# Scaling token tiles before a plain transpose, and quartering the first two weight tiles, in the head of a hybrid transformer block

## The chip, the cores and the metric

The kernel runs on one core of a Trainium2 chip. The metric is the device time of one execution in microseconds (us). A core has five engines with queues of their own: TensorE (PE in the profile, its weight loads PEld), VectorE (DVE), ScalarE (ACT), GpSimd (POOL) and SyncE (SP, which here only issues transfers). They wait for each other through semaphores.

## The reference

One layer, 1024 tokens of width 1024, float32:

```python
hn = rms_norm(x, attn_norm)                       # x * rsqrt(mean(x*x) + 1e-6) * gain
proj = hn @ w_in                                  # one projection for three head groups
x = x + concat(gated_delta_net(proj), multi_scale_pool(proj), latent_attention(proj)) @ w_out
hf = rms_norm(x, ffn_norm)
gate, up = split(hf @ w_gate_up)
x = x + (silu(gate) * up) @ w_down
```

The change touches only `hn` and the first columns of `proj`: 40 narrow columns (decay and beta inputs of the delta rule, and the shared rope key), and the first 128 of the query latents.

## The kernel before

The projection is computed with features on partitions: `proj` transposed, in tiles of 128 columns of `w_in` by 1024 tokens. Each float32 operand is split in a high part of reduced precision (float32r) and the rest, a low part; a product is high x high + high x low + low x high, summed in PSUM over 8 slices of 128 (KT). So `hn` is needed transposed and split, as `act_hi` and `act_lo`, 128 x 8 x 1024 each.

The head of the program makes these from 8 token tiles (TT) of 128 x 1024, one after another, t = 0 to 7:

- SP loads x tiles 0 to 3 into the four `raw` buffers of the weights, then the narrow columns of `w_in` (`small_raw`, short pieces of 32 and 128 bytes), waits until ScalarE's small transfers have landed (`rows_loaded`: convolution weights, norm weights, positions), and loads x tiles 4 to 7. Weight tiles come after that, in `load_in_tile`, when the turn of an x tile has freed a buffer.
- ScalarE squares tile t with a row sum (L1281), three tiles ahead. POOL makes the factor rsqrt(mean + eps), `rstd`, in two small operations (L1105, L1106), and writes a diagonal matrix of it, `x_diag` (L1109).
- TensorE turns the tile: `turn_x` (L2157) multiplies each of 8 blocks of 128 x 128 by the diagonal, which transposes and scales at once. A pair of PSUM banks holds the result, two pairs alternate.
- VectorE takes it out of PSUM into `stage`, multiplied by the norm weight of each feature (`x_gain`, L1605). The norm weights are columns here (`cols`), turned by TensorE from rows in `turn_rows`.
- ScalarE writes the high part from `stage` (L1297), VectorE the low part (`x_low`, L1612).

The first two weight tiles are done in this head, between the turns: tile 0 holds the narrow columns (high and low part side by side, 80 rows; `w_hi[0]`), tile 1 the first latent columns. Each is computed in two halves of 512 tokens: `small_half` and `early_gemm` (L2199, L2166). Their ends are `gemm_done` 1 and 2. After them come 8 small transposes of the narrow result (L2235), for which VectorE must have copied it out of PSUM (`smallT`, L1707), and the remaining 20 weight tiles as full products of 1024 tokens (`gemm`, L2190).

Two more pieces stand in this stretch of the queues. After its last low part VectorE computes the arguments of the rotary sines (13 small operations, L1673 to L1689); ScalarE takes their sine (L1305). After that ScalarE's queue holds the high split of weight tile 2 (L1302, waits for `gemm_done` 1), and VectorE's its low split (L1631) and the copy `smallT`. TensorE's first full tile waits for both.

The order within each engine is the order of the program text; nothing is reordered.

## Time and profile before

| | us |
|---|---|
| three runs | 1194.84, 1198.63, 1200.91 (median 1198.63) |
| the profiled execution | 1196.36 |
| its span, first to last instruction | 1194.4 |
| TensorE busy | 1182.5 (99%) |
| VectorE busy | 812.9 (68%) |
| ScalarE busy | 444.7 (37%) |
| POOL busy | 391.2 (33%) |

The profiled execution took 1196.36 us, of which 1194.4 lie between its first and last instruction; it lies 2.3 us under the median of the runs. Times in the rows below count from the span's start. The granted clock is given as a share of TensorE's full speed of 2.4 GHz. Matmuls overlap: the time between the starts of two is what one costs, and the duration shown is longer.

### The profile page before, as it was taken

How to read it: one execution, taken by the hardware profiler on the slowest of the kernel's cores; microseconds unless marked ns; L12 is line 12 of the kernel's file. 1: busy time of each engine (PE TensorE's matmuls, PEld its weight loads, DVE VectorE, ACT ScalarE, POOL GpSimd, SP SyncE). 2: the span in 40 equal slices, each digit the busy share in tenths (PEclk: the TensorE clock that was granted, in tenths of full speed). 3: DMA queues.
4: the chain of work that ended last, by engine and by line, in shares of the span. 5: the costliest groups of instructions: out<-in, count | busy, mean ns of one | idle time of the engine just before them, and what ended most of it. 6: DMA issues, size and time to landing. Idle time of an engine off the chain costs nothing.

```text
span 1194.4 us, 16504 instructions
## 1 busy us (share of the span) xinstructions
PE 1182.5 (99%) x6051; PEld 978.5 (82%) x6051; DVE 812.9 (68%) x1242; ACT 444.7 (37%) x777; POOL 391.2 (33%) x359
## 2 busy tenths in 40 slices
PE   9999999999999999999999999999999999999998
PEld 8888878887788888888788888888888888888886
DVE  6547777997778764447655656656565587868686
ACT  6222222432333332355433333333333353535242
POOL 6001111450221221024456565665665346000000
PEclk9999999999999999999999999999999999999999
DMA  8411344673575210424246666554684369565544
GB/s 253 139 36 36 102 121 122 191 242 102 146 243 155 72 49 1 159 88 124 63 154 212 206 194 204 185 176 143 210 308 141 114 207 312 174 198 172 174 143 164
DMA packets 197761, 186.15 MB, mean 156 GB/s; under 512 B 24269, under 2 KB 153699, under 8 KB 197682
## 3 DMA queue, kind: packets, MB, share of 16 engines
q1 hardware_dynamic: 197494, 185.05, 49.1%
q8 instruction: 48, 0.79, 0.3%
q14 instruction: 31, 0.25, 0.1%
q10 hardware_dynamic: 188, 0.06, 0.0%
HBM read 126.75 MB, written 57.26 MB: 154 GB/s over the span
## 4 chain that ended last, share of the span: by engine, by line
PE 49%; DMA 1%; DVE 1%; issue 1%; POOL 0%; SPq 0%; ACT 0%; ACTq 0%; POOLq 0%; DVEq 0%
PE ps L2573 33%; PE ps L2578 15%; DMA w_pair<-hidden 1%; DVE x L2132 0%; DMA d_pair_0A<-hidden 0%; DVE dop L2054 0%; DMA hidden_sums<-hid_sum 0%; SPq L923 0%; POOL hid_sum L1225 0%; DVE wop_lo L2048 0%; POOL hid_prev L1220 0%; POOL hid_prev L1222 0%; ACT hT L1539 0%; PE ps L2510 0%; ACT dop L1517 0%
## 5 line engine op out<-in xcount | busy, mean ns | idle before, releaser
L2573 PE MATMUL ps<-xop,wop_hi 128*128 128x512 f32 x1232 | 380.9, 390 | 2.3 <-issue 2.3
L2573 PEld LDWEIGHTS ps<-xop,wop_hi 128*128 128x128 f32 x1232 | 231.8, 188 | 51.1 <-issue 2.7
L2573 PE MATMUL ps<-xop,wop_lo 128*128 128x512 f32 x616 | 240.3, 390 | 0.0
L2578 PE MATMUL ps<-dop,wop_hi 128*128 128x512 f32 x440 | 136.2, 391 | 1.3 <-DVE x L2132 1.3
L2573 PEld LDWEIGHTS ps<-xop,wop_lo 128*128 128x128 f32 x616 | 116.0, 188 | 24.2
L2048 DVE TENSOR_TENSOR wop_lo<-w_sumS,wop_hi 128x512 fp32r<-128x512 f32 (+1 forms) x104 | 85.7, 826 | 66.2 <-ACT wop_hi L1509 66.2
L2048 DVE TENSOR_TENSOR wop_lo<-w_pair,wop_hi 128x512 fp32r<-128x512 f32 (+1 forms) x76 | 83.5, 1100 | 35.0 <-ACT wop_hi L1509 35.0
L2132 DVE TENSOR_TENSOR x<-x,ps 128x512 f32<-128x512 f32 x112 | 76.6, 684 | 41.7 <-PE ps L2578 41.6
L2190 PE MATMUL ps<-act_hi,w_hi 128*128 128x512 f32 x320 | 100.7, 396 | 0.2 <-DVE stage L1761 0.2
L2578 PEld LDWEIGHTS ps<-dop,wop_hi 128*128 128x128 f32 x440 | 81.8, 188 | 20.8 <-issue 2.1
L2190 PE MATMUL ps<-act_lo,w_hi 128*128 128x512 f32 x320 | 98.7, 390 | 0.0
L2190 PE MATMUL ps<-act_hi,w_lo 128*128 128x512 f32 x320 | 98.6, 389 | 0.0
L2578 PE MATMUL ps<-dop,wop_lo 128*128 128x512 f32 x220 | 85.7, 389 | 0.0
L1509 ACT ACTIVATE wop_hi<-w_sumS 128x512 fp32r<-128x512 f32 (+1 forms) x104 | 63.3, 609 | 57.7 <-PE ps L2573 44.6
L2190 PEld LDWEIGHTS ps<-act_lo,w_hi 128*128 128x128 f32 x320 | 60.1, 188 | 12.8
L2190 PEld LDWEIGHTS ps<-act_hi,w_lo 128*128 128x128 f32 x320 | 60.1, 188 | 12.7
L1509 ACT ACTIVATE wop_hi<-w_pair 128x512 fp32r<-128x512 f32 (+1 forms) x76 | 46.4, 611 | 60.4 <-PE ps L2573 48.0
L2190 PEld LDWEIGHTS ps<-act_hi,w_hi 128*128 128x128 f32 x320 | 58.7, 188 | 12.2 <-issue 0.9
L1631 DVE TENSOR_TENSOR w_lo<-raw,w_hi 128x1024 fp32r<-128x1024 f32 x20 | 26.1, 1306 | 50.1 <-ACT w_hi L1302 50.0
L1207 POOL TENSOR_TENSOR w_sumS<-w_pair 128x512 f32<-128x512 f32 (+1 forms) x26 | 33.4, 1284 | 68.1 <-DVE wop_lo L2048 61.0
L1196 POOL TENSOR_TENSOR w_sumS<-w_pair,w_sumS 128x512 f32<-128x512 f32 (+1 forms) x26 | 35.9, 1380 | 43.3 <-DVE wop_lo L2048 33.9
L2578 PEld LDWEIGHTS ps<-dop,wop_lo 128*128 128x128 f32 x220 | 41.3, 188 | 8.6
(354 smaller groups left out, 2154.6 us busy)
## 6 DMA issues: line engine op xcount, KB each, us to landing
w_pair<-in_w_gate_up SPq DMA_DIRECT2D x44, 512.0 KB, 5.3
hidden<-up SPq DMA_DIRECT2D x22, 512.0 KB, 2.9
wd_rows<-in_w_down SPq DMA_DIRECT2D x22, 512.0 KB, 5.2
raw<-in_w_in SPq DMA_DIRECT2D x21, 512.0 KB, 4.5
wd_raw<-down_sums SPq DMA_DIRECT2D x12, 768.0 KB, 7.6
down_sums<-wd_rows SPq DMA_DIRECT2D x33, 256.0 KB, 2.6
wd_raw<-in_w_down SPq DMA_DIRECT2D x9, 768.0 KB, 8.0
qkv_kept<-qkv_st SPq DMA_DIRECT2D x12, 512.0 KB, 5.3
```

The costliest lines, as they stand in the source:

```text
L1196: pool.tensor_tensor(w_sum["S4"][:, 0:kh, :], w_pair[n % 2][0][:, kh:2 * kh, :], w_sum["S2"][:, 0:kh, :], ALU.subtract).then_inc(sums_read ...
L1207: pool.tensor_tensor(s1, a21, a22, ALU.add).then_inc(sums_ready, 1)
L1509: act.activation(wop_hi[q % RING][:, 0:kh, :], src, ACT.Copy).then_inc(wop_high, 1)
L1631: dve.tensor_tensor(w_lo[slot][:, :, :], raw[rawslot][:, :, :], w_hi[slot][:, :, :].bitcast(f32), ALU.subtract).then_inc(raw_used, 1)
L2048: dve.tensor_tensor(wop_lo[q % RING][:, 0:kh, :], src, wop_hi[q % RING][:, 0:kh, :].bitcast(f32), ALU.subtract).then_inc(wop_ready, 1)
L2132: dve.tensor_tensor(part, part, bank, ALU.add).then_inc(added, 1)
L2190: last = pe.matmul(ps[0:rows, pair + h, :], w[:, k, 0:rows], a[:, k, h * BANK:(h + 1) * BANK], start=(k == 0 and w is whi and a is a_hi), ...
L2573: last = pe.matmul(ps[:, bank, :].rearrange("p (t n) -> p t n", n=P), w[:, k, :], a[:, k, :, :], start=(p in ("P1", "P2", "P7") and k == 0 ...
L2578: last = pe.matmul(ps[:, bank, :], w[:, k, :], a[:, k, :], start=(p in ("P1", "P2", "P7") and k == 0 and w is wop_hi[s] and a is hi), stop ...
```

## The change

- x tiles 0 to 3 no longer lie in the weight buffers, so weight tiles don't wait for turns. SP loads x0, x1, the narrow columns, x2, x3, weight tile 1, x4 to x7, with no wait between. The constants wait for the norm row.
- The norm weight is loaded as a row, broadcast to all 128 partitions (512 KB in SBUF), first in ScalarE's queue of transfers.
- VectorE scales each token tile in place before the turn: x times factor (one per token) times the norm row, in one instruction with two tensor operands (`x_scale`). The diagonal matrix and its POOL operation are gone, and so is `x_gain`.
- TensorE turns the scaled tile by transposes with the identity. ScalarE writes the high part straight from PSUM, and VectorE the low part from PSUM and the high part; a PSUM pair is free when its low part is done (`h_ready`) and no longer after `x_gain`.
- ScalarE squares two tiles ahead, where it was three.
- The first two weight tiles are computed in quarters of 256 tokens, in a written order between the turns.

```diff
     kr_sq = sgT[:, 3, 576:832].rearrange("p (t n) -> p t n", t=TT)
     assert KT * SMALL <= 320
     x_sq = prep[:, 0, :]
-    x_diag = [prep[:, 1 + s, 0:P] for s in range(2)]
-    x_in = [raw[t][:, :, :].rearrange("p k n -> p (k n)") for t in range(RAW)] + [cT[:, j, :] for j in range(2)] + [x_six[:, :], pz[:, 0, :]]
-    C_CONV, C_ATTN, C_FFN, C_QA, C_KVA, C_GDN, C_POOL, C_POS, C_QK = 0, 48, 56, 64, 66, 67, 68, 70, 78
+    x_gain_row = prep[:, 2, :]
+    x_in = [sgT[:, j, :] for j in range(3)] + [prep[:, 1, :]] + [cT[:, j, :] for j in range(2)] + [x_six[:, :], pz[:, 0, :]]
+    C_CONV, C_FFN, C_QA, C_KVA, C_GDN, C_POOL, C_POS, C_QK = 0, 48, 56, 58, 59, 60, 62, 70
 
     ctx = ExitStack()
...
@@ -666,17 +670,11 @@
 
         @block.sync
         def _(sp):
-            for t in range(RAW):
+            def load_x(t):
                 sp.dma_start(x_in[t], x[0, t * P:(t + 1) * P, :]).then_inc(x_here(t)[0], 16)
 
-            sp.dma_start(small_raw[:, :, 0:2 * GDN_HEADS], w_in_v[:, :, OFF_A:OFF_POOL]).then_inc(small_loaded, 16)
-            sp.dma_start(small_raw[:, :, 2 * GDN_HEADS:SMALL],
-                         w_in_v[:, :, OFF_KR:OFF_KR + ROPE]).then_inc(small_loaded, 16)
-            sp.wait_ge(rows_loaded, 8 * 16)
-            for t in range(RAW, TT):
-                sp.dma_start(x_in[t], x[0, t * P:(t + 1) * P, :]).then_inc(x_here(t)[0], 16)
-
             def load_constants():
+                sp.wait_ge(prep_loaded, 16)
                 sp.dma_start(ab_rows[:, 0, :], a_log[0].partition_broadcast(P)).then_inc(prep_loaded, 16)
                 sp.dma_start(ab_rows[:, 1, :], dt_bias[0].partition_broadcast(P)).then_inc(prep_loaded, 16)
...
@@ -693,9 +691,7 @@
 
             def load_in_tile(m, s):
 
-                if m <= RAW:
-                    sp.wait_ge(x_turned, m % RAW + 1)
-                else:
+                if m > RAW:
                     sp.wait_ge(raw_used, m - RAW + 1)
                 sp.dma_start(raw[s][:, :, :], w_in_v[:, :, ds(proj_col(m), P)]).then_inc(x_loaded[s], 16)
 
...
@@ -752,9 +748,20 @@
                 sp.dma_start(e_d[c, :, :, :], pE[b][:, :, :]).then_inc(prep_kept[b], 16)
                 sp.dma_start(a_d[c, :, :, :], pA[b][:, :, :]).then_inc(prep_kept[b], 16)
 
+            for t in range(2):
+                load_x(t)
+            sp.dma_start(small_raw[:, :, 0:2 * GDN_HEADS], w_in_v[:, :, OFF_A:OFF_POOL]).then_inc(small_loaded, 16)
+            sp.dma_start(small_raw[:, :, 2 * GDN_HEADS:SMALL],
+                         w_in_v[:, :, OFF_KR:OFF_KR + ROPE]).then_inc(small_loaded, 16)
+            for t in range(2, RAW):
+                load_x(t)
+            load_in_tile(1, 1)
+            for t in range(RAW, TT):
+                load_x(t)
+
             KEEP_LAG, QK_LAG = 7, 6
             for m in range(1, IN_ALL + KEEP_LAG):
-                if m < IN_ALL:
+                if 1 < m < IN_ALL:
                     load_in_tile(m, m % RAW)
                 if m == 2:
...
@@ -1103,11 +1110,7 @@
             for t in range(TT):
                 pool.wait_ge(x_sumsq, t + 1)
                 link(pool.tensor_scalar(meansq[:, t:t + 1], ssq[:, t:t + 1], 1.0 / D_MODEL, EPS, ALU.mult, ALU.add))
-                link(pool.tensor_tensor(rstd[:, t:t + 1], meansq[:, t:t + 1], half_neg[:, 0:1], ALU.pow))
-                if t >= 2:
-                    pool.wait_ge(x_turned, t - 1)
-                pool.tensor_tensor(x_diag[t % 2], ident[:, :], rstd[:, t:t + 1].broadcast_to([P, P]),
-                                   ALU.mult).then_inc(diag_ready, 1)
+                pool.tensor_tensor(rstd[:, t:t + 1], meansq[:, t:t + 1], half_neg[:, 0:1], ALU.pow).then_inc(x_rstd, 1)
 
 
...
@@ -1264,13 +1267,13 @@
         def _(act):
             link = Chain(act, act_chain)
 
+            act.dma_start(x_gain_row, attn_norm[0].partition_broadcast(P)).then_inc(prep_loaded, 16)
             act.dma_start(rows[0:48, :], conv_w[0].rearrange("j (f p) -> (j f) p", p=P)).then_inc(rows_loaded, 16)
...
@@ -1281,21 +1284,20 @@
                 act.activation(x_sq, x_in[t], ACT.Square,
                                accum_out=ssq[:, t:t + 1]).then_inc(x_sumsq, 1)
 
-            AHEAD = 3
+            AHEAD = 2
             for t in range(AHEAD):
                 x_square(t)
             for t in range(TT):
                 if t + AHEAD < TT:
                     x_square(t + AHEAD)
-                if t == 2:
+                act.wait_ge(x_turned, t + 1)
+                act.activation(act_hi[:, :, tile_cols(t)], x_turned_view(t), ACT.Copy).then_inc(x_high, 1)
+                if t == 0:
                     act.wait_ge(small_loaded, 2 * 16)
                     act.activation(w_hi[0][:, :, 0:SMALL], small_raw, ACT.Copy).then_inc(hi_split, 1)
-                if t == 5:
+                if t == 1:
                     act.wait_ge(x_loaded[1], loaded_count(1))
                     act.activation(w_hi[1][:, :, :], raw[1][:, :, :], ACT.Copy).then_inc(hi_split, 1)
-                act.wait_ge(bank_pair_free, t + 1)
-                act.activation(act_hi[:, :, tile_cols(t)], stage[t % 2][:, :].rearrange("p (k n) -> p k n", k=KT),
-                               ACT.Copy).then_inc(stage_read, 1)
             def split_hi(m, slot, rawslot, rnd):
...
@@ -1591,40 +1593,35 @@
             link = Chain(dve, dve_chain)
 
 
-            dve.wait_ge(rows_loaded, 8 * 16)
-            dve.tensor_copy(pos_f, pos_i[0:TT, :]).then_inc(mid_dve.sem, 1)
-            dve.wait_ge(mid_pe.sem, mid_pe.after("cols"))
-            link(dve.tensor_copy(cols[:, 0:C_POS + TT], ps[:, 3, 0:C_POS + TT]))
-
-            def x_gain(t):
-
-                dve.wait_ge(x_turned, t + 1)
+            def x_scale(t):
+                dve.wait_ge(x_rstd, t + 1)
+                dve.scalar_tensor_tensor(x_in[t], x_in[t], rstd[:, t:t + 1], x_gain_row, ALU.mult, ALU.mult).then_inc(x_scaled, 1)
+
+            def x_low(t):
+                dve.wait_ge(x_high, t + 1)
+                dve.tensor_tensor(act_lo[:, :, tile_cols(t)], x_turned_view(t), act_hi[:, :, tile_cols(t)].bitcast(f32),
+                                  ALU.subtract).then_inc(h_ready, 1)
+
+            dve.wait_ge(prep_loaded, 16)
+            for t in range(TT):
+                x_scale(t)
                 if t >= 2:
-                    dve.wait_ge(h_ready, t - 1)
-                pair = 4 + (t % 2) * 2
-                dve.tensor_tensor(stage[t % 2][:, :].rearrange("p (k n) -> p k n", k=KT),
-                                  ps[:, pair:pair + 2, :].rearrange("p a (k n) -> p (a k) n", n=P),
-                                  cols[:, C_ATTN:C_ATTN + KT].unsqueeze(2).broadcast_to([P, KT, P]),
-                                  ALU.mult).then_inc(bank_pair_free, 1)
-
-            def x_low(t):
-                dve.wait_ge(stage_read, t + 1)
-                dve.tensor_tensor(act_lo[:, :, tile_cols(t)], stage[t % 2][:, :].rearrange("p (k n) -> p k n", k=KT),
-                                  act_hi[:, :, tile_cols(t)].bitcast(f32), ALU.subtract).then_inc(h_ready, 1)
-
-            for t in range(TT):
-                x_gain(t)
-                if t >= 1:
-                    x_low(t - 1)
-                if t == 3:
+                    x_low(t - 2)
+                if t == 2:
                     dve.wait_ge(hi_split, 1)
                     dve.tensor_tensor(w_hi[0][:, :, SMALL:2 * SMALL], small_raw, w_hi[0][:, :, 0:SMALL].bitcast(f32),
                                       ALU.subtract).then_inc(raw_used, 1)
-                if t == 5:
+                    dve.wait_ge(rows_loaded, 7 * 16)
+                    dve.tensor_copy(pos_f, pos_i[0:TT, :]).then_inc(mid_dve.sem, 1)
+                if t == 3:
                     dve.wait_ge(hi_split, 2)
                     dve.tensor_tensor(w_lo[1][:, :, :], raw[1][:, :, :], w_hi[1][:, :, :].bitcast(f32),
                                       ALU.subtract).then_inc(raw_used, 1)
-            x_low(TT - 1)
+                if t == 4:
+                    dve.wait_ge(mid_pe.sem, mid_pe.after("cols"))
+                    link(dve.tensor_copy(cols[:, 0:C_POS + TT], ps[:, 3, 0:C_POS + TT]))
+            for t in range(TT - 2, TT):
+                x_low(t)
 
             def split_lo(m, slot, rawslot):
...
@@ -2150,28 +2148,13 @@
                 pe.transpose(ps[:, 3, C_POS:C_POS + TT], pos_f, ident[0:TT, 0:TT]).then_inc(mid_pe.sem, 1)
 
             def turn_x(t):
-                pe.wait_ge(diag_ready, t + 1)
+                pe.wait_ge(x_scaled, t + 1)
                 if t >= 2:
-                    pe.wait_ge(bank_pair_free, t - 1)
+                    pe.wait_ge(h_ready, t - 1)
                 for k in range(KT):
-                    last = pe.matmul(ps[:, 4 + (t % 2) * 2 + k // 4, (k % 4) * P:(k % 4 + 1) * P],
-                                     x_in[t][:, k * P:(k + 1) * P], x_diag[t % 2], start=True, stop=True)
+                    last = pe.transpose(ps[:, 4 + (t % 2) * 2 + k // 4, (k % 4) * P:(k % 4 + 1) * P],
+                                        x_in[t][:, k * P:(k + 1) * P], ident[:, :])
...
 
 
-            def small_half(a, first, last):
+            HALF_BANK = BANK // 2
+
+            def quarter(m, q, parts, first, last):
+                rows = 2 * SMALL if m == 0 else P
+                at = slice(q % 2 * HALF_BANK, (q % 2 + 1) * HALF_BANK)
                 for k in range(KT):
-                    pe.matmul(ps[0:2 * SMALL, 0, :], w_hi[0][:, k, 0:2 * SMALL], a[:, k, 0:BANK],
-                              start=(first and k == 0), stop=(last and k == KT - 1), skip_group_check=True)
-
+                    for n, (w, a) in enumerate(parts):
+                        op = pe.matmul(ps[0:rows, 2 * m + q // 2, at], w[:, k, 0:rows], a[:, k, q * HALF_BANK:(q + 1) * HALF_BANK],
+                                       start=(first and q % 2 == 0 and k == 0 and n == 0),
+                                       stop=(last and k == KT - 1 and n == len(parts) - 1), skip_group_check=True)
+                return op
+
+            def narrow_high(q):
+                pe.wait_ge(x_high, 2 * q + 2)
+                return quarter(0, q, ((w_hi[0], act_hi),), True, False)
+
+            def narrow_low(q):
+                pe.wait_ge(h_ready, 2 * q + 2)
+                return quarter(0, q, ((w_hi[0], act_lo),), False, True)
+
+            def first_tile_quarter(q):
+                return quarter(1, q, ((w_hi[1], act_hi), (w_hi[1], act_lo), (w_lo[1], act_hi)), True, True)
+
+            for t in range(3):
+                turn_x(t)
             pe.wait_ge(raw_used, 1)
-            pe.wait_ge(stage_read, TT // 2)
-            small_half(act_hi, True, False)
-            turn_x(TT - 2)
-            pe.wait_ge(h_ready, TT // 2)
-            small_half(act_lo, False, True)
-            turn_x(TT - 1)
+            narrow_high(0)
+            turn_x(3)
+            turn_rows()
+            narrow_low(0)
             pe.wait_ge(raw_used, 2)
-            early_gemm(1, 0, range(KT))
-            pe.wait_ge(h_ready, TT)
-            early_gemm(0, 1, range(KT)).then_inc(gemm_done, 1)
-            early_gemm(1, 1, range(KT)).then_inc(gemm_done, 1)
+            first_tile_quarter(0)
+            turn_x(4)
+            narrow_high(1)
+            narrow_low(1)
+            turn_x(5)
+            first_tile_quarter(1)
+            turn_x(6)
+            narrow_high(2)
+            narrow_low(2)
+            turn_x(7)
+            first_tile_quarter(2)
+            narrow_high(3)
+            narrow_low(3).then_inc(gemm_done, 1)
+            first_tile_quarter(3).then_inc(gemm_done, 1)
 
             def latent_sums(t):
                 for k in (0, 2):
```

Semaphore counts elsewhere are renumbered; the sine arguments and everything behind the head stay as they are.

## Rows read from the trace of the kernel before

**Rows 1.** The page: busy time of each engine, share of the span, instructions.
```profile
PE 1182.5 (99%) x6051; PEld 978.5 (82%) x6051; DVE 812.9 (68%) x1242; ACT 444.7 (37%) x777; POOL 391.2 (33%) x359
```
**Rows 2.** Waits of the first 75 us: total, times, longest.
```profile
PE ps L2157 <- DVE stage L1605: 0.7, 2, 0.4
```
**Rows 3.** Timeline of TensorE in the head: start, duration, instruction, count.
```profile
9.95 5.62 PE L2157 MATMUL ps<-prep,raw 128*128 128x128 f32 x48
...
25.68 1.95 PE L2157 MATMUL ps<-prep,pz 128*128 128x128 f32 x16
...
41.88 0.39 PE L2166 MATMUL ps<-act_hi,w_lo 128*128 128x512 f32 x1
42.12 0.72 PE L2235 MATMUL ps<-ident,prep 80*128 80x80 f32 x8
42.63 0.70 PE L2190 MATMUL ps<-act_hi,w_hi 128*128 128x512 f32 x2
```
**Rows 4.** Timeline of VectorE in the head.
```profile
16.96 1.23 DVE L1605 TENSOR_TENSOR stage<-ps,cols 128x1024 f32<-128x1024 f32 x1
18.10 1.22 DVE L1612 TENSOR_TENSOR act_lo<-stage,act_hi 128x1024 fp32r<-128x1024 f32 x1
19.23 0.48 DVE L1621 TENSOR_TENSOR w_hi<-sgT,w_hi 128x320 fp32r<-128x320 f32 x1
...
31.54 0.29 DVE L1673 TENSOR_TENSOR prep<-cols,prep 128x128 f32<-128x128 f32 x1
...
35.72 0.29 DVE L1689 TENSOR_SCALAR prep<-prep 128x256 f32<-128x256 f32 x1
...
39.17 1.22 DVE L1707 COPY prep<-ps 80x1024 f32<-80x1024 f32 x1
```
**Rows 5.** Timeline of ScalarE in the head.
```profile
5.07 1.06 ACT L1281 ACTIVATE prep<-raw 128x1024 f32<-128x1024 f32 x1
...
36.05 0.42 ACT L1305 ACTIVATE trig<-prep 128x256 f32<-128x256 f32 x1 [4.38 <-DVE prep L1689]
36.87 1.06 ACT L1302 ACTIVATE w_hi<-raw 128x1024 fp32r<-128x1024 f32 x1 [0.40 <-PE ps L2166]
```
**Rows 6.** Timeline of POOL: factor and diagonal of the first tile.
```profile
6.31 0.19 POOL L1105 TENSOR_SCALAR meansq<-ssq 128x1 f32<-128x1 f32 x1 [2.08 <-ACT prep L1281]
6.59 0.55 POOL L1106 TENSOR_TENSOR rstd<-meansq,half_neg 128x1 f32<-128x1 f32 x1
7.22 0.40 POOL L1109 TENSOR_TENSOR prep<-ident,rstd 128x128 f32<-128x128 f32 x1
```
**Rows 7.** Timeline of TensorE at a later turn, made of transposes.
```profile
560.11 1.09 PE L2510 MATMUL ps<-ident,hT 128*128 128x128 f32 x8 [0.56 <-ACT hT L1539]
560.96 0.70 PE L2573 MATMUL ps<-xop,wop_hi 128*128 128x512 f32 x2
```
**Rows 8.** TensorE, 275.9 to 276.6 us: timeline, then the 256-column group.
```profile
275.99 0.64 PE L2302 MATMUL ps<-kh,qh 105*128 105x512 f32 x3
276.46 0.40 PE L2190 MATMUL ps<-act_hi,w_hi 128*128 128x512 f32 x1
L2302 PE MATMUL ps<-kh,qh 105*128 105x256 f32 x2 | 0.4, 280 | 0.0
```
**Rows 9.** Groups by form: busy us, mean ns, idle before.
```profile
L1739 DVE SCALAR_TENSOR_TENSOR pz<-sgT 64x1023 f32<-64x1023 f32 x1 | 1.2, 1218 | 0.0
```
**Rows 10.** Transfers: issue time, then size and us to landing, then a window.
```profile
3.21 1.40 SPq L673 DMA_DIRECT2D sgT<-in_w_in  x1
sgT<-in_w_in SPq DMA_DIRECT2D x1, 128.0 KB, 6.5
3.75:5.63 1.88, 1.88 (x11) 1.88 (x10) 0.00 (x0) 1.84 (x2) 0.48 (x15) 1.00 1.02 405
```
**Rows 11.** Windows at a stall: us, busy by engine, PEclk, DMA, GB/s.
```profile
569.39:571.71 2.32, 0.00 (x1) 0.02 (x1) 2.32 (x4) 1.75 (x4) 0.47 (x1) 1.00 0.00 0
572.38:575.79 3.41, 3.41 (x10) 2.66 (x9) 2.84 (x5) 0.00 (x0) 0.42 (x1) 0.50 0.02 5
```

More of the change, by code:

```diff
@@ L264, in xop @@
         return xop_26[:, :, j - 2, low, :, :].rearrange("p t k n -> p k t n")
[L266 removed]
+    rows = prep[0:62, 3, 0:P]
     pos_i = nc.alloc_sbuf_tensor_at("pos_i", [P, P], i32, offset=R2 + 4 * SEQ * 4)
@@ L1747, in conv @@
                 feature = QKV_ORDER[f]
-                dve.wait_ge(stage_read if f < 2 else qkv_silu, TT if f < 2 else f - 1)
+                if f >= 2:
+                    dve.wait_ge(qkv_silu, f - 1)
                 src, dst = pair_of(m), stage[m % 2]
@@ L2152, in turn_x @@
             def turn_x(t):
-                pe.wait_ge(diag_ready, t + 1)
+                pe.wait_ge(x_scaled, t + 1)
                 if t >= 2:
-                    pe.wait_ge(bank_pair_free, t - 1)
+                    pe.wait_ge(h_ready, t - 1)
                 for k in range(KT):
-                    last = pe.matmul(ps[:, 4 + (t % 2) * 2 + k // 4, (k % 4) * P:(k % 4 + 1) * P],
-                                     x_in[t][:, k * P:(k + 1) * P], x_diag[t % 2], start=True, stop=True)
+                    last = pe.transpose(ps[:, 4 + (t % 2) * 2 + k // 4, (k % 4) * P:(k % 4 + 1) * P],
+                                        x_in[t][:, k * P:(k + 1) * P], ident[:, :])
                 last.then_inc(x_turned, 1)
-            def early_gemm(m, h, ks):
-                rows = 2 * SMALL if m == 0 else P
-                parts = ((w_hi[m], act_hi), (w_hi[m], act_lo)) + (((w_lo[m], act_hi),) if m else ())
-                for k in ks:
-                    for n, (w, a) in enumerate(parts):
-                        last = pe.matmul(ps[0:rows, 2 * m + h, :], w[:, k, 0:rows], a[:, k, h * BANK:(h + 1) * BANK],
-                                         start=(k == 0 and n == 0), stop=(k == KT - 1 and n == len(parts) - 1),
-                                         skip_group_check=True)
-                return last
-            for t in range(TT - 2):
-                turn_x(t)
-                if t == 0:
-                    turn_rows()
             def gemm(whi, wlo, a_hi, a_lo, pair, kts, signal, rows=P, tail=None, middle=None):
```

41 lines of the change are left out of this document (21 added, 20 removed).

## The prediction

> **What bounds the kernel now.** I read the page's busy times first: TensorE is busy 99% of the span [rows 1], so a gain must shorten TensorE's own work or its start. The change touches only the head of the program, the part ahead of the first full-width weight tile. In the list of waits TensorE's idle time in that head is two short stalls of 0.7 us together [rows 2]. The timeline then shows what fills the head. Three diagonal products of x tiles (48 instructions, two for each of 24 products) take 5.62 us, so a tile costs 1.87 us and eight cost 15.0 us [rows 3]. The last turn starts at 25.68; from its end at about 27.5 to 42.1 the engine has 14.6 us of products of the first two weight tiles without a pause (the last starts at 41.88). At 42.12 the eight small turns start and at 42.63 the first full-width tile [rows 3]. After that TensorE hardly stops, so I measure the change by one number: **when TensorE restarts at those small turns, now 42.12.** A shift of it passes to the end one for one.
>
> What else must be done by 42.12 is a chain that the products cover today. behind VectorE's last low part the sine arguments run from 31.54 to 36.01 (4.47 us); ScalarE's sine ends at 36.47; its next weight split starts at 36.87, behind the products, and takes 1.06; VectorE's copy of the narrow result ends at 40.39 [rows 4, 5]. It has 1.7 us to spare at its end, and 0.4 us between sine and split.
>
> **What is removed.** Each turn becomes eight transposes. The trace has that form: eight start at 560.11 and the next matmul starts at 560.96, 0.85 us [rows 7]. So TensorE saves 8 x (1.87 - 0.85) = 8.2 us. POOL loses eight small products; they lay beside other work and I cost them at nothing: without that cover they would be 0.4 us a tile [rows 6]. VectorE exchanges a gain out of PSUM (pitch 1.14 us, start to start [rows 4]) for a scale-and-gain of two SBUF operands. The nearest form, over 1023 columns on 64 partitions, takes 1218 ns [rows 9], the same as the operation removed, so I take 1.14 again. The Trainium skill (Vector Engine (DVE) Microarchitecture Reference, Points that are easy to get wrong) says that this kind of instruction with two SBUF sources that aren't bf16 runs at half rate. The row disagrees; if the rule held, it would be some 1.1 us more for each tile, and its time stands with the rivals.
>
> **What is added on TensorE.** The two weight tiles are now computed by quarters of 256 columns: 160 products where there were 80 of 512. One row shows the size: a 512 and two 256-column products start at 275.99 and the next work at 276.46 [rows 8]. Less 0.23 for the 512 (the gap from 41.88 to 42.12 [rows 3]), a 256-column product takes 0.12 us with its own weight load. Eight are 0.96, twenty-four 2.88, all 160 are 19.2, against 80 x 0.23 = 18.4 now: 0.8 us more. Bounds: 0.107 if only columns counted, 0.19 if each had to wait for its weight load; the row decides for 0.12. TensorE's own work in the head falls by 7.4 us. The question is whether it can be fed.
>
> **What is moved in the queues.** The narrow columns of the first weights (short pieces) now go ahead of x tile 2, and a 512 KB broadcast of the norm row runs on ScalarE's queue beside x tile 0. So when x2 lands, the bytes moved are one gain row, three x tiles and the narrow columns: the same as four x tiles and the narrow columns now. Those are down at 3.21 + 6.5 = 9.7 us [rows 10]. I take 9.7 for x2. Below: 8.4, if the short pieces cost only their bytes at 405 GB/s (512 KB in 1.3 us [rows 10]). Above: 11.5, if broadcast or pieces run slower by one such tile and a half. The waits that SP loses only bring weight tiles 2 to 4 forward; they are not late now. The constants wait for the gain row, which lands long before they are used. The transfers of rows and positions go behind the gain row; they are first used on VectorE at about 15.
>
> **The new chain.** ScalarE's queue has the square of tile 2 ahead of the first high part, and VectorE has scale 2 ahead of low part 0, and TensorE's turn 2 waits for low part 0. So x2's arrival holds all three.
> - From an arrival to a usable factor: square at 5.07, factor done at 6.59 + 0.55 = 7.14 [rows 5, 6], 2.1 us, with hand-overs 2.3. Scale 2 starts at 9.7 + 2.3 = 12.0.
> - VectorE then does scale 2, low 0, the narrow split (0.48, about 0.4 start to start), a small copy (0.2, an estimate from the 0.29 us operations [rows 4]), scale 3 and low 1: 4 x 1.14 + 0.6 + 0.1 = 5.3. Turn 3 may start at 17.3.
> - TensorE from there is back to back: turn 3 (0.85), the turned rows (0.3, estimate), narrow low part 0 (0.96), first tile quarter 0 (2.88), turn 4, two narrow parts, turn 5, quarter 1, turn 6, two narrow parts, turn 7. That is 5 x 0.85 + 0.3 + 5 x 0.96 + 2 x 2.88 = 15.1, with turn 7's tail 0.2: turn 7 ends at 32.6.
> - Then high part 7 on ScalarE (1.06), low part 7 (1.14), sine arguments (4.47), sine (0.42), weight split high (1.06) and low (1.14), copy of the narrow result (1.22): 10.5, and seven hand-overs of some 0.06: 10.9 [rows 4, 5]. TensorE restarts at 43.5.
>
> Behind turn 7 TensorE has only 2.88 + 0.96 + 0.96 + 2.88 = 7.7 us left, where it had 14.6. So it stands for about 3 us at the end of the head, on a chain that today is covered. The head gets **43.5 - 42.1 = 1.4 us longer** though TensorE does 7 us less.
>
> One more price. At 569.39 TensorE stood for 2.3 us, worked 0.7 us, and then the granted clock was 0.50, the 1.2 GHz level, for 3.41 us, in which it started 10 matmuls at half rate: 1.7 us lost [rows 11]. The new stall of 3 us at the end of the head is longer, and a second one of some 2.7 us stands ahead of turn 2 (turn 1 ends at about 11.8, low 0 at 14.4). I count one such fall as likely. The sum is 1.4 + 1.7 = 3.1 us: 1196.36 + 3.1 = 1199.5 against the profiled execution's own time. The median of the three runs is 2.3 us above that execution (1198.63), which would make it 1201.7; I predict 1201, the upper of the two rounded towards the lower. Without any fall the first sum is 1197.8.
>
> **Rivals.**
> - *Slower by over 0.5%, the clock stays low through the head.* With 1 us transposes and gaps, TensorE does little between 8 and 17 us, and the fall may come before turn 3 and last two or three times 3.41 us, until the quarters have run for a while, and once more at the end. From turn 3 every half-rate stretch lies on the chain: 1.7 us each. Two in the head and one at the end give 1.4 + 5.1 = 6.5 us, 1203 (1205 on the median); three in the head give 8.2. It decides if the low clock reaches beyond about 19.5. For it: the 2.3 us row. Against it: in no row do transposes stand alone, and in the head now the clock is whole. The Trainium skill (TensorE: Matmul & The Clock Gate, PE-mode transpose) says that transposes don't bring the full clock; no run here shows it. Chance 0.23.
> - *Faster.* If x2 lands by 8.3, scale 2 follows scale 1 directly; scale 0 can't start before 7.2 (the square starts at 5.07 behind a table load). Low 1 then ends at 14.7 to 15.7 and the restart falls to 40.9 to 41.9: 1195 to 1196. A gain over 0.5% (6 us) needs a restart by 36. TensorE's own work alone (9.4 + 6.8 + 0.3 + 19.2 = 35.7) would give that, but VectorE's doesn't: 16 operations at 1.14 and 2.1 us of splits from 8.2 on end at 28.5, and 8.5 us of sine and split follow, 37.0. Chance of a small gain 0.16, of one over 0.5% 0.07, for a cover that I don't see.
> - *The scale runs at half rate.* The chain to low 1 gets 2 to 3 us longer, the rest of VectorE's list holds the later turns, the restart comes at about 48: 1196.4 + 6.2, 1203, slower. The row speaks against it: 0.03.
> - *Each 256-column product waits for its weight load.* 0.19 us each: some 8 us, 1205. The row speaks against it: 0.02.
>
> **How the numbers follow.** The forecast (restart between 42.2 and 45.5, with one fall or none) has 0.49; its own range is 1197 to 1204. Under half a per cent, 6 us, is about what a measurement of this kernel can't tell from no change. Within it lie the forecast and the small gains: 0.49 + 0.16 = 0.65. Slower: 0.23 + 0.03 + 0.02 = 0.28. Faster: 0.07. The range for 8 in 10 goes from 1195 (small gains) to 1208 (three half-rate stretches on the median).
>
> **What the new profile would show.** Eight transposes in 0.85 us; scale operations of 1.22 us; pairs of 256-column products 0.12 apart; square 2 waiting for x2 until about 9.7; turn 2 waiting for VectorE; turn 7 ending near 32.6; sine arguments starting near 35 with TensorE idle for 3 us ahead of the small turns, which start near 44 to 46; granted clock of 0.5 after that stall, perhaps before quarter 0. The prediction is wrong if the small turns start before 41 (the chain behind turn 7 is shorter or turn 7 is earlier), if they start after 47 (clock, half rate), or if stages behind the head move by themselves.

## The result and the profile after

The changed kernel takes 1201.69 us (median of 20 runs, 1198.88 to 1205.38), the kernel before 1197.12 us in the same series (20 runs, 1194.18 to 1207.97). The ratio is 1.0031, 95% interval [1.0016, 1.0045]: 0.31% of 1197.1 is 3.7 us slower, with bounds of 1.9 and 5.4; the two medians lie 4.6 us apart. Either lies within half a per cent, and the forecast was 1201. The profiled execution (1198.97 us) is the second shortest of the 20, with a mean granted clock of 0.999 where the 20 have a median of 0.9945. Its span is 1197.2 us, 2.8 longer than before.

The page's busy times, as in [rows 1]:

```profile
PE 1176.2 (98%) x6067; PEld 977.2 (82%) x6067; DVE 814.5 (68%) x1242; ACT 444.6 (37%) x777; POOL 384.5 (32%) x351
```

TensorE is busy 6.3 us less, and the kernel is slower. The page counts the whole program, with one half-clock stretch in either profile. From the first turn to the small turns alone TensorE was busy 33.6 us (window 7.80 to 42.12) and is now 28.6 (9.00 to 45.28): 5.0 us less. The waits of the first 75 us show what became of that:

```profile
PE ps L2246 <- DVE prep L1704: 3.1, 1, 3.1
PE ps L2155 <- DVE act_lo L1602: 2.7, 1, 2.7
PE ps L2155 <- DVE sgT L1598: 2.6, 2, 1.7
```

Before, this list held 0.7 us [rows 2]. Now TensorE waits for the first scaled tiles (L1598), at turn 2 for low part 0 (L1602), and ahead of the small turns for VectorE's copy of the narrow result (L1704). The timeline of TensorE in the head, as in [rows 3]:

```profile
10.02 1.07 PE L2155 MATMUL ps<-ident,sgT 128*128 128x128 f32 x8 [1.71 <-DVE sgT L1598]
...
15.70 1.08 PE L2155 MATMUL ps<-ident,sgT 128*128 128x128 f32 x8 [2.67 <-DVE act_lo L1602]
16.52 1.97 PE L2187 MATMUL ps<-act_hi,w_hi 128*80 128x256 f32 x8
18.55 1.78 PE L2155 MATMUL ps<-ident,prep 128*128 128x128 f32 x8
...
20.61 1.16 PE L2187 MATMUL ps<-act_lo,w_hi 128*80 128x256 f32 x8
...
24.48 1.04 PE L2155 MATMUL ps<-ident,cT 128*128 128x128 f32 x8
25.27 1.16 PE L2187 MATMUL ps<-act_hi,w_hi 128*80 128x256 f32 x8
26.27 1.07 PE L2187 MATMUL ps<-act_lo,w_hi 128*80 128x256 f32 x8
27.18 1.03 PE L2155 MATMUL ps<-ident,cT 128*128 128x128 f32 x8
...
33.62 1.03 PE L2155 MATMUL ps<-ident,pz 128*128 128x128 f32 x8
...
45.28 0.77 PE L2246 MATMUL ps<-ident,prep 80*128 80x80 f32 x8 [3.06 <-DVE prep L1704]
```

The last turn starts 7.9 us later than before (33.62 against 25.68), although each turn is 1 us shorter. The small turns start at 45.28, where they started at 42.12: 3.16 us later. The narrow part at 16.52 and turn 3 at 18.55 are drawn out: 1.97 and 1.78 us, where the same forms take 1.16 and 1.03 a few rows down. The window of that stretch has the reason (us, busy by engine, PEclk, DMA share, GB/s):

```profile
16.62:20.03 3.41, 3.35 (x17) 3.00 (x16) 3.41 (x4) 2.72 (x5) 1.35 (x3) 0.50 1.06 363
```

The granted clock is 0.50, the 1.2 GHz level, for 3.41 us, right behind the 2.67 us wait ahead of turn 2. The chain behind turn 7 stands on VectorE and ScalarE, as in [rows 4, 5]:

```profile
35.75 1.22 DVE L1602 TENSOR_TENSOR act_lo<-ps,act_hi 128x1024 fp32r<-128x1024 f32 x1 [1.48 <-ACT act_hi L1294]
36.90 0.28 DVE L1670 TENSOR_TENSOR prep<-cols,prep 128x128 f32<-128x128 f32 x1
...
41.07 0.29 DVE L1686 TENSOR_SCALAR prep<-prep 128x256 f32<-128x256 f32 x1
42.87 1.23 DVE L1628 TENSOR_TENSOR w_lo<-raw,w_hi 128x1024 fp32r<-128x1024 f32 x1 [1.50 <-ACT w_hi L1304]
44.01 1.21 DVE L1704 COPY prep<-ps 80x1024 f32<-80x1024 f32 x1
```
```profile
34.69 1.03 ACT L1294 ACTIVATE act_hi<-ps 128x1024 fp32r<-128x1024 f32 x1 [1.67 <-PE ps L2155]
...
41.40 0.42 ACT L1307 ACTIVATE trig<-prep 128x256 f32<-128x256 f32 x1 [4.38 <-DVE prep L1686]
41.73 1.99 ACT L1304 ACTIVATE w_hi<-raw 128x1024 fp32r<-128x1024 f32 x2
```

High part 7, low part 7, 4.46 us of sine arguments, sine, split of weight tile 2, copy, and only then the small turns: from turn 7's end at 34.65 that is 10.63 us, and the last product of the first tile starts at 41.94.

### The profile page after: what moved, and what is told of

Same layout as the page of the kernel before. It is cut to its first block, busy times and chain, and to the rows that moved or that the text cites. A ratio compares the mean times of both kernels' runs of the same rounds, so it can differ in the third digit from the quotient of the medians.

```text
span 1197.2 us, 16517 instructions
## 1 busy us (share of the span) xinstructions
PE 1176.2 (98%) x6067; PEld 977.2 (82%) x6067; DVE 814.5 (68%) x1242; ACT 444.6 (37%) x777; POOL 384.5 (32%) x351
## 4 chain that ended last, share of the span: by engine, by line
PE 52%; issue 0%; ACT 0%; DVE 0%
PE ps L2584 35%; PE ps L2589 18%; ACT hT L1541 0%; PE ps L2521 0%; DVE x L2130 0%
## 5 line engine op out<-in xcount | busy, mean ns | idle before, releaser
L1199 POOL TENSOR_TENSOR w_sumS<-w_pair,w_sumS 128x512 f32<-128x512 f32 (+1 forms) x26 | 35.8, 1378 | 43.7 <-DVE wop_lo L2046 34.3
```

Source lines behind the costliest of these rows:

```text
L1199: pool.tensor_tensor(w_sum["S4"][:, 0:kh, :], w_pair[n % 2][0][:, kh:2 * kh, :], w_sum["S2"][:, 0:kh, :], ALU.subtract).then_inc(sums_read ...
```

## The experiments

All kernels but the last are the changed kernel with one edit or a few, or none. My theory: the loss is the chain behind turn 7, which the products no longer cover, with x2's landing and one half-clock stretch on top. The main rival: the difference stands behind the head, and the restart of TensorE at the small turns is no measure of it. The table collects what the texts below speak of; "turn 7" is its end, "stall" the wait ahead of the small turns, and the time is one execution where no median is named. Half clock further on isn't in the table: eight of the 13 profiles have one more stretch of 3.4 us near 575 us, and two have 6.8 us or more of it in the attention stage (320 to 345 us).

| kernel | turn 7 | stall | small turns | half clock, head | half clock behind the stall | time |
|---|---|---|---|---|---|---|
| before | 27.6 | 0 | 42.12 | none | none | 1196.36 |
| before, again | 28.16 | 0 | 42.65 | none | none | 1196.11 |
| changed | 34.65 | 3.06 | 45.28 | 3.4 | none | 1198.97 |
| changed, again | 33.99 | 3.06 | 44.62 | none | 3.4 | 1200.17 |
| sine later | 34.34 | 0.73 | 42.64 | 6.8 | none | 1197.15 |
| sine later, timed | 34.69 | 0.74 | 42.99 | 3.4 | none | 1198.68 (median) |
| turns earlier | 30.99 | 0 | 43.09 | 10.2 | none | 1195.93 |
| x2 first | 33.31 | 3.07 | 43.93 | none | 3.4 | 1198.98 |
| extra matmuls | 33.94 | 3.06 | 44.58 | none | 3.4 | 1199.61 |
| halves | 32.13 | 0 | 46.63 | 13.7 | none | 1203.06 |
| sine later, x2 first, extra | 33.08 | 0.73 | 41.38 | none | none | 1196.49 |
| the same, turns earlier | 31.37 | 0 | 40.60 | none | none | 1194.22 (median) |
| the same, no extra matmuls | 31.46 | 0 | 40.71 | none | none | 1195.08 (median) |

**Sine later.** The sine arguments and the sine go behind the split of weight tile 2 and the copy of the narrow result.

```diff
                     dve.tensor_copy(smallT, ps[0:2 * SMALL, 0:2, :].rearrange("p a n -> p (a n)")).then_inc(
                         bank_pair_free, 1)
+                    sine_arguments()
...
-            act.wait_ge(sin_args, 1)
-            act.activation(trig[:, :, :, :].rearrange("p a t f -> p (a t f)"), sin_in, ACT.Sin).then_inc(trig_ready, 1)
...
                 split_hi(m + 2, m % 2, (m + 2) % RAW, loaded_count(m + 2))
+                if m == 0:
+                    act.wait_ge(sin_args, 1)
+                    act.activation(trig[:, :, :, :].rearrange("p a t f -> p (a t f)"), sin_in, ACT.Sin).then_inc(trig_ready, 1)
```

> The changed kernel, but the sine arguments on VectorE and the sine on ScalarE stand behind the split of weight tile 2 and the copy of the narrow result. Theory (the chain behind turn 7 is what TensorE waits for at the end of the head): the 3.1 us stall ahead of the small turns goes, these start at 42.7 to 43.0 instead of 45.28, and the full tile after them is not held up by the sine. Rival (the head is longer because of the half clock and the quarters on TensorE): the small turns stay near 45.

The row of TensorE's timeline at the small turns:

```profile
42.64 0.77 PE L2250 MATMUL ps<-ident,prep 80*128 80x80 f32 x8 [0.73 <-DVE prep L1707]
```

The restart comes 2.64 us earlier and the wait falls from 3.06 to 0.73, with turn 7 still at 34.3. So the chain on VectorE and ScalarE holds the end of the head, as the theory says. The same kernel was timed later, against the kernel before:

> The changed kernel with only the sine arguments and the sine moved behind the split of weight tile 2, now timed. If the restart of TensorE at the small turns passes to the end one for one, the median falls from the changed kernel's 1.0031 of the kernel before by the 2.6 us of the restart (0.22%), to a ratio of about 1.0009 (1.000 to 1.002). If the difference of the changed kernel came mainly from behind the head, the ratio stays near 1.003.

1198.68 us against 1197.47 (22 runs), ratio 1.0008 [0.9993, 1.0023]. By the middle values the edit takes back 0.23% of the changed kernel's 0.31%, which is the 2.6 us of the restart; each ratio has some 0.15% of uncertainty either way. The median of the mean granted clocks is 0.9945 in both series, so the clock doesn't make this difference. The main rival falls as the whole of the loss; what it may keep stands under *What stays open*. (The profile taken with these runs starts its small turns at 42.99.)

**Turns earlier.** On TensorE, turns 4 to 7 go ahead of products that need no new tile.

```diff
             narrow_low(0)
+            turn_x(4)
             pe.wait_ge(raw_used, 2)
             first_tile_quarter(0)
-            turn_x(4)
+            turn_x(5)
             narrow_high(1)
+            turn_x(6)
             narrow_low(1)
-            turn_x(5)
+            turn_x(7)
             first_tile_quarter(1)
...
+            first_tile_quarter(2)
             first_tile_quarter(3).then_inc(gemm_done, 1)
```

> The changed kernel, but turns 4 to 7 go ahead of quarters 0 and 1 of the first tile as soon as VectorE lets them, and all narrow quarters ahead of the last two quarters of the first tile. Theory: turn 7 ends near 30.3 instead of 34.65, the sine arguments end near 37, the stall at the end of the head goes, and the small turns start at 42.5 to 43, then set by TensorE's own work. Rival (turn 7 waits for VectorE, not for the quarters ahead of it in TensorE's queue): turn 7 stays beyond 33 and the small turns beyond 44.5.

Two rows of TensorE's timeline, turn 7 and the small turns:

```profile
29.95 1.04 PE L2155 MATMUL ps<-ident,pz 128*128 128x128 f32 x8
...
43.09 0.72 PE L2246 MATMUL ps<-ident,prep 80*128 80x80 f32 x8
```

Turn 7 is 3.7 us earlier than in the changed kernel, and the small turns follow the products without a wait, 2.2 us earlier; both come a little later than I expected. They still start 1 us later than in the kernel before, with the clock at 0.50 for 10.2 us of the head. The order of the turns is a second way to cover the same chain.

**x2 first.** SP issues x2 ahead of the narrow columns.

```diff
-            for t in range(2):
+            for t in range(3):
                 load_x(t)
...
-            for t in range(2, RAW):
+            for t in range(3, RAW):
                 load_x(t)
```

> The changed kernel, but x tile 2 is loaded ahead of the narrow columns. Theory (the arrival of x2 holds the square, the scale and turn 2): x2 lands near 8.6 instead of 11.0, scale 2 starts near 11.8 instead of 13.13, and everything behind it to the small turns comes 1.0 to 1.4 us earlier (44.0). Rival (VectorE or the narrow columns hold turn 2 and the first narrow product anyway): the small turns move by less than 0.4 us.

The rows of SP's transfers, of the changed kernel first, then of this one (start, duration of the issue):

```profile
2.18 2.31 SPq L754 DMA_DIRECT2D sgT<-in_w_in  x1
4.54 3.21 SPq L674 DMA_DIRECT2D sgT<-in_x  x1
7.79 0.43 SPq L674 DMA_DIRECT2D prep<-in_x  x1
```
```profile
0.79 1.34 SPq L674 DMA_DIRECT2D sgT<-in_x  x3
...
3.02 2.50 SPq L754 DMA_DIRECT2D sgT<-in_w_in  x1
5.56 3.51 SPq L674 DMA_DIRECT2D prep<-in_x  x1
```

Whichever tile stands behind the short pieces, its issue takes 3.2 to 3.5 us where another takes 0.4 to 0.7. In the changed kernel that tile is x2, and its square on ScalarE (first row below) starts at 11.04. Here (second row) it is x3, and the square of x2 starts at 9.78, where I expected x2 near 8.6. Scale 2 starts at 12.48 against 13.13, 0.7 later than I expected, and the small turns at 43.93. The gain, 1.35 us, is as expected but is no measure of x2 alone: the half-clock stretch left the head too, and stood right behind the stall.

```profile
11.04 1.06 ACT L1284 ACTIVATE prep<-sgT 128x1024 f32<-128x1024 f32 x1 [1.46 <-DMA sgT<-in_x]
```
```profile
9.78 1.06 ACT L1284 ACTIVATE prep<-sgT 128x1024 f32<-128x1024 f32 x1 [0.75 <-DMA sgT<-in_x]
```

**Extra matmuls.** 21 products of a constant with itself, into a free bank, stand in the gaps ahead of turns 0 to 2. They compute nothing that is used.

```diff
+            keep_busy(7)
+            turn_x(0)
+            keep_busy(3)
+            turn_x(1)
+            keep_busy(11)
+            turn_x(2)
```

> The changed kernel with 21 extra matmuls of ones on TensorE in the gaps ahead of turns 0, 1 and 2 (results unused). Theory: the granted clock stays at 1.00 through the head; the first narrow product takes 0.96 us instead of 1.9, turn 3 0.85 instead of 1.7, and as turn 3 still waits for low part 1 at 18.4, the small turns come 0.9 to 1.1 us earlier (44.3). Rival (the half clock is most of the loss): 1.7 us or more earlier, 43.6 or less. Other rival (the gaps don't cause the fall): the clock falls as before and nothing moves.

The window 16 to 21 us has a granted clock of 1.00, and the small turns start at 44.58, 0.70 earlier, a little less than expected. Turn 3 starts at 18.55 as in the changed kernel, but now behind a wait:

```profile
18.55 1.06 PE L2155 MATMUL ps<-ident,prep 128*128 128x128 f32 x8 [0.86 <-DVE act_lo L1602]
```

So one half-clock stretch in the head costs 0.7 us of the restart and not 1.7: VectorE's low part holds turn 3 until then, and in the changed kernel TensorE's slower narrow products only fill that wait. But now the clock fell behind the stall, for 3.4 us: the small turns are 2.46 us later than in the kernel before, and the first of the `g_log` products, which started at 75.40 there, is 4.13 us later.

**The changed kernel once more.**

> The changed kernel once more, one profile. The small turns start at 45.0 to 45.6 again, behind a stall of 3 us. If the waits for query rows in the attention stage (1.3 and 1.1 us in its first profile) belong to the change, they stand here too; if they vary from run to run, they are other or absent. The half-clock stretch stands once, in the head or right behind the stall.

The small turns and the window right behind them, in this execution:

```profile
44.62 1.33 PE L2246 MATMUL ps<-ident,prep 80*128 80x80 f32 x8 [3.06 <-DVE prep L1704]
```
```profile
16.57:19.98 3.41, 2.56 (x22) 2.09 (x20) 3.41 (x4) 3.10 (x6) 1.24 (x3) 1.00 1.06 364
44.82:48.23 3.41, 3.41 (x14) 2.90 (x14) 2.01 (x2) 1.06 (x1) 0.00 (x0) 0.52 0.96 291
```

The same kernel on another execution: no half clock in the head, the small turns at 44.62, 0.66 us earlier, just below the range that I had set, and the stretch behind the stall in its place. TensorE was busy 2.40 of the 6 us from 10 to 16 here and 2.46 in the first profile, so its work ahead of the stretch tells no difference. The first `g_log` product starts at 79.57, 4.17 us behind the kernel before, and in the first profile at 78.61, 3.21 behind. This confirms the 0.7 us without any extra matmul. The 3.7 us of the ratio lie between 3.21 and 4.17, but that is no proof that nothing else differs: see *What stays open*. The waits for query rows in the attention stage, that the expectation speaks of, stood here too (1.2 and 1.1 us).

**Halves.** The first two weight tiles in halves of 512 tokens again, in the order that the kernel before has; the scale and the transposes stay.

```diff
+            for t in range(6):
+                turn_x(t)
+                if t == 3:
+                    turn_rows()
+            pe.wait_ge(raw_used, 1)
+            narrow_high(0)
+            turn_x(6)
+            narrow_low(0)
+            turn_x(7)
+            pe.wait_ge(raw_used, 2)
+            first_tile_half(0)
+            narrow_high(1)
+            narrow_low(1).then_inc(gemm_done, 1)
+            first_tile_half(1).then_inc(gemm_done, 1)
```

> The changed kernel with the first two weight tiles in halves of 512 tokens, in the order of the kernel before. Theory (TensorE waits for VectorE early on, and quarters only fill a part of that time): turn 7 ends near 31, there is no stall ahead of the small turns, these start near 45.4, as late as with quarters (45.28), now set by TensorE's own 14.6 us behind turn 7. Rival (the quartering is what costs time): the small turns start below 44.

A window from the head (columns as above):

```profile
14.50:27.90 13.40, 9.99 (x41) 8.03 (x42) 13.16 (x15) 9.70 (x14) 6.02 (x13) 0.53 0.98 299
```

With turns and gaps alone up to turn 5, TensorE ran at the 1.2 GHz level for 13.7 us. The small turns start at 46.63 without a wait: from turn 7's end at 32.13 it has 14.5 us of products, as the kernel before had, but turn 7 ends 4.5 us later than there. Without the quarters the small turns come 1.35 us later still, 1.2 more than I expected, so going back to halves in this order is no repair. What the quarters by themselves cost or gain isn't shown: 13.7 us at half clock stand in this run, 3.4 in the changed kernel.

**Sine later, x2 first, extra matmuls together**, in the changed kernel's written order (17 extra matmuls instead of 21, since x2's gap is shorter).

> The changed kernel with the sine later, x2 ahead of the narrow columns and 17 extra matmuls of ones, its written order of turns and quarters kept. Theory: the gains of the single repairs add up, 2.6 for the sine, 1.35 for x2, and no half clock before 45: small turns at 41.3 to 41.7, with a short wait of 0.5 to 0.8 us for the copy of the narrow result. Rival (they overlap): 42.3 or later.

```profile
41.38 0.77 PE L2258 MATMUL ps<-ident,prep 80*128 80x80 f32 x8 [0.73 <-DVE prep L1707]
```

The small turns start at 41.38, as expected: the gains add up. From 45.28 the sine gives 2.64, x2 0.65 (by scale 2), the clock 0.66, which would be 41.33.

**The same with an earlier turn order** (turn 5 with turn 4, turn 6 ahead of quarter 1, turn 7 behind it, the last two quarters at the end).

> The changed kernel with four repairs together: the sine behind the split of weight tile 2, x tile 2 ahead of the narrow columns, 17 extra matmuls of ones (unused) in TensorE's first gaps, and an order on TensorE in which turns 4 to 7 come earlier and the narrow quarters end ahead of the last two quarters. Theory (arrival of x2, chain behind turn 7, clock): no stall ahead of the small turns, clock 1.00 through the head, small turns at 41.0 to 41.6, 1197.1 - 0.8 = 1196.3 against the kernel before, ratio 0.998 to 1.001. Rival (something outside the head makes the changed kernel slower): the small turns come early and the ratio stays at 1.002 or above.

1194.22 us (11 runs) against 1196.03 of the kernel before (15 runs), ratio 0.9981 [0.9961, 1.0001]. The small turns:

```profile
40.60 0.72 PE L2258 MATMUL ps<-ident,prep 80*128 80x80 f32 x8
```

They start with no wait, 1.5 us ahead of the kernel before and 0.4 ahead of what I expected. The interval just reaches 1; by the middle value edits of the head alone have turned the sign.

**The same without the extra matmuls.**

```diff
-            keep_busy(6)
-            turn_x(0)
-            keep_busy(3)
-            turn_x(1)
-            keep_busy(8)
-            turn_x(2)
+            for t in range(3):
+                turn_x(t)
             pe.wait_ge(raw_used, 1)
             narrow_high(0)
             turn_x(3)
             turn_rows()
             narrow_low(0)
             pe.wait_ge(raw_used, 2)
             first_tile_quarter(0)
             turn_x(4)
             turn_x(5)
             narrow_high(1)
             narrow_low(1)
             turn_x(6)
             first_tile_quarter(1)
             turn_x(7)
             narrow_high(2)
             narrow_low(2)
             narrow_high(3)
             narrow_low(3).then_inc(gemm_done, 1)
             first_tile_quarter(2)
             first_tile_quarter(3).then_inc(gemm_done, 1)
```

> Sine later, x2 ahead of the narrow columns and the earlier turns, without the extra matmuls of the combined kernel that ran before. If the clock is what the extra matmuls bought, one half-clock stretch or more stands in the head and the small turns start at 41 to 42.5; the ratio is 0.998 to 1.000. If the extra matmuls did nothing, the small turns start at 40.6 as there and the ratio is 0.998.

1195.08 us (10 runs) against 1197.47 (22 runs), ratio 0.9987 [0.9975, 0.9998]. VectorE's copy and TensorE's small turns:

```profile
37.46 1.21 DVE L1707 COPY prep<-ps 80x1024 f32<-80x1024 f32 x1
```
```profile
40.59 0.28 PE L2191 MATMUL ps<-act_hi,w_lo 128*128 128x256 f32 x1
40.71 0.72 PE L2250 MATMUL ps<-ident,prep 80*128 80x80 f32 x8
```

The copy is done 2 us before it is needed, the products run into the small turns, and the clock is whole in the head. The extra matmuls had bought nothing in this execution. This version beats the kernel before by an interval that excludes 1, if only by 0.13%: 1.6 us, where the restart is 1.4 us earlier. Not all of the 1.6 need be the restart's: outside its span, from first to last instruction, the kernel before takes 2.0 us (median of these 22 runs), the edited kernel 1.7.

**The kernel before once more.**

> The kernel before, unchanged, for a second profile. Theory (the loss sits in the head; waits for query rows in the attention stage and the half clock near 570 us vary from run to run): small turns at 42.1 again, attention waits between 0 and 1.3 us. Rival (the attention waits of 1.3 and 1.1 us belong to the change): none of them here.

```profile
8.31 2.02 PE L2157 MATMUL ps<-prep,raw 128*128 128x128 f32 x16 [0.74 <-POOL prep L1109]
```

The small turns start at 42.65 and the execution takes 1196.11 us. The first turn came 0.46 us later here, so the restart of one kernel moves by half a microsecond between executions without any fall of the clock. The half-clock stretch at 572 us [rows 11] is absent, though the 2.3 us wait ahead of it is there. The attention stage has no wait for query rows, which is what the rival said.

## Why the prediction was right, step by step

**The bound was the right one.** TensorE's own work in the head was forecast 7.4 us shorter; measured from the first turn it is 5.0 us less busy with the half-clock stretch in it, and 6.5 less in the second profile, without it (27.1 us). The time was forecast from the restart at the small turns, and by their middle values the timed kernels bear that out in both directions: restarts 0.5 to 0.9 us later than 42.12 (sine later) give a ratio of 1.0008, 1.4 us earlier gives 0.9987, 2.5 to 3.2 later (and the clock behind it) 1.0031. In single profiles the shift doesn't arrive unchanged; *What stays open* has the numbers.

**The operations.** Turn 4 takes 0.79 us to the next start, a narrow part 0.91 to 1.00, quarter 0 2.88 (21.60 to 24.48): the 0.85, 0.96 and 2.88 of the sum. The products of 256 columns start 0.12 us apart, and the rival in which each waits for its weight load is out. The scale, from the trace's timeline of VectorE:

```profile
13.13 1.28 DVE L1598 SCALAR_TENSOR_TENSOR sgT<-sgT,rstd,prep 128x1024 f32<-128x1024 f32 x1 [1.25 <-POOL rstd L1113]
14.33 1.22 DVE L1602 TENSOR_TENSOR act_lo<-ps,act_hi 128x1024 fp32r<-128x1024 f32 x1
```

1.28 us, and 1.20 to the next start, where the sum had 1.14. The Trainium skill (Vector Engine (DVE) Microarchitecture Reference, Points that are easy to get wrong) would have this form at half rate; the row beside a low part of 1.22 us doesn't agree, and the rival that rested on it is out.

**The step that was mis-sized: x2's arrival.** The prediction took 9.7 because the bytes ahead were the same, and named 11.5 as a bound in case the pieces ran slower. Measured: about 11.0 (its square starts at 11.04). The sum went by the bytes ahead alone; in SP's queue x2's own issue stood for 3.21 us behind the short pieces, until 7.75. In the kernel before, SP waited for `rows_loaded` behind them, and nothing showed it. With x2 ahead of them the square starts at 9.78 and scale 2 at 12.48 (forecast 12.0). That run takes x2 out of the queue behind the pieces and out of their traffic at once, so how the 1.3 us divide between the issue and the transfer isn't shown.

**The chain behind turn 7** was forecast at 10.9 us and is 10.63; the stall at "about 3" and is 3.06.

**The clock.** One fall was counted, and one stands in each of the two profiles of the changed kernel, but not always where it was put, and not at its price. In the head it costs the restart 0.66 to 0.70 us; behind the stall, where nothing else covers TensorE, it costs 1.65 to 1.67 (the lateness at the first `g_log` product less that of the small turns, in three profiles), which is the 1.7 of the forecast. The sum in measured terms: 43.93 with x2 first and no fall in the head; 0.69 more for x2's place in the queue, 44.62; 0.66 more for the fall, 45.28. The first of them is 0.4 above the forecast's 43.5; the way from x2's square to scale 2 took 2.70 us (9.78 to 12.48) where the sum had 2.3. So the restart without a fall was forecast 1.1 too early, and the 1.7 for the fall was 1.0 too much in the one execution and right in the other. In the first the two errors cancel (3.16 us for a sum of 3.1): that agreement is luck. In the second the former stays (4.17).

**The number.** 1201 against 1201.69 is luck too, in part. The forecast's upper bound came from a median of three runs, 1198.63; the median of 20 is 1197.12, and with the sum of 3.1 that gives 1200.2. The measured loss is larger than the sum, 3.7 us by the ratio and 4.6 between the medians.

**The rivals.** *The clock stays low through the head* was not this kernel, but the kernel with halves is just that case: 13.7 us, and 1203 us in its one execution. The rule that the prediction cited beside it, that transposes don't bring the full clock (the Trainium skill, TensorE: Matmul & The Clock Gate, PE-mode transpose), agrees with that run, but the run doesn't tell transposes from gaps: both were there. *Faster* was given no cover; the cover exists, but in another order of the text, not in the change: the sine behind the copy, and the turns ahead of the products.

**What stays open.** Why the half-clock stretch falls now in the head and now behind the stall. And in the attention stage TensorE waits for query rows in both profiles of the changed kernel (two waits, from 1.1 to 1.3 us), which it doesn't in the two profiles of the kernel before:

```profile
PE ps L2313 <- DMA qh<-queries_kept: 1.3, 1, 1.3
PE ps L2454 <- DMA qh<-low_rows: 1.1, 1, 1.1
```

Of the nine profiles of edited kernels five have one or both (sine later in both its profiles, turns earlier, x2 first, and the first of the combined kernels) and four have none; the start of the small turns doesn't sort them. They were not pursued with an edit. The prediction named "stages behind the head move by themselves" as a sign that it is wrong, and in the profiles that sign is there. Against the kernel before, the changed kernel is 3.16 us late at the small turns, 3.21 at 75 us, 5.49 at the product behind the 2.3 us wait (577.21 against 571.72), and 2.26 at the last product (1193.08 against 1190.82). The waits for query rows add 2.4 us; later the kernel before loses as much or more by a half-clock stretch of its own (1.7) and by waits for `x` (1.3 us in this profile, 1.6 in its second), which the changed kernel has not or hardly (0 and 0.3). That the end shows about the shift of the restart is thus, in this pair, a balance of other things. If the waits for query rows came in every execution of a changed head and those for `x` in none, sine later would be some 2 us behind the kernel before (0.9 and 2.5, less 1.3); the upper bound of its ratio is 2.8 us, so this isn't excluded.

Nor do the profiles show how much half clock the timed executions have. The mean granted clock of the changed kernel's 20 runs has a median of 0.9945 (0.991 to 0.999; both profiles have 0.999), that of the kernel before 0.999 and 0.998 in the two later series. One stretch of 3.41 us takes some 0.0014 off the mean, so the median run of the changed kernel has two or three stretches more than the kernel before or than its own profiles. Where they stand and what they cost wasn't seen in this kernel; the profile of sine later that took 1202.66 us (mean 0.993) has its own at 320.5 to 327.3 and 340.9 to 344.3 us, in the attention stage. A part of the 3.7 us may be theirs. The two combined kernels with earlier turns have 0.999 with the extra matmuls and 0.996 without, so over many runs these may do something that the one profile doesn't show.

## What to carry to other kernels

Taking work from the busiest engine gains nothing where the work behind it, on other engines, was hidden by just that time: before costing the saving, follow the chain from the last shortened step to the next point where all engines meet, and compare it with what the busy engine has left to do there. Then move what that point doesn't need (here the sine) behind it, and what feeds the chain (here the turns) ahead. A load that others wait for is better not put behind transfers of many short pieces in the same queue, even if these have few bytes (here 160 KB).

## What the runs showed of the hardware that was not expected

- The issue of a 512 KB transfer took 3.2 to 3.5 us behind two transfers of 32 and 128 byte pieces, and 0.4 to 0.7 us elsewhere, on the same queue.
- The same wait can be followed by half clock or not: behind the stall of 3.06 us TensorE ran at 1.2 GHz for 3.41 us in three profiles of four, and in the fourth the stretch had stood in the head; behind the 2.3 us wait near 570 us it fell in one profile of the kernel before and not in the other, and in eight of all 13.
- The price of 3.41 us at half clock goes from 0.66 to 1.67 us, with what else is on the path.
